# One order of work for all engines, or one order for each, in a hybrid LRU and block-attention layer

## What was changed

Each compute engine gets an order string of its own (PE_ORDER, ACT_ORDER, DVE_ORDER, POOL_ORDER); SyncE follows DVE's. The expansion `rx` moves from DVE to GpSimd, into two buffers, from a bf16 scale. One `mt` transposes the masks of two head pairs, at rows 0 and 64. The w_ada product runs with the loop over kt outside and sums its eight parts on DVE. The constants are loaded in two parts, GATE later, x tiles 2 and 3 behind w_ada's seventh part, and the v columns of w_in ahead of the k columns; tile 1's x goes to three buffers. The step `km` (mean of k) and `gx` (two exponentials of the LRU gate) become steps of their own in the orders. The selection product covers only the past blocks.

```diff
-def make_plan():
-    row, at = rows(), [0] * 64
-    plan = [("ada", 0, 0)] + [("xd", 0, u) for u in range(4)]
...
+def orders():
+    out = []
+    for order, row in zip((PE_ORDER, ACT_ORDER, DVE_ORDER, POOL_ORDER), rows()):
+        at, plan = [0] * len(row), []
+        for c in order:
+            r = ord(c) - 97 if c >= "a" else ord(c) - 39
+            plan.append(row[r][at[r]])
+            at[r] += 1
+        out.append(plan)
+    return out
...
             if k == "ada":
                 w.wait_ge(d_par, "scb")
-                for ft in range(16):
-                    for kt in range(8):
-                        w.wait_ge(ld_ada[kt], 0)
-                        o = e.matmul(wb(st)[:, ft * 2:ft * 2 + 2], WADA[:, kt, ft * 128:(ft + 1) * 128],
-                                     SMB[:, kt:kt + 9:8], start=(kt == 0), stop=(kt == 7))
+                for kt in range(8):
+                    w.wait_ge(ld_ada[kt], 0)
+                    for ft in range(16):
+                        o = e.matmul(wb(st)[:, kt * 32 + ft * 2:kt * 32 + ft * 2 + 2], WADA[:, kt, ft * 128:(ft + 1) * 128],
+                                     SMB[:, kt:kt + 9:8], start=True, stop=True)
...
             elif k == "mt":
-                H, hp = i, i % 4
-                w.wait_ge(d_sel, H // 4)
+                w.wait_ge(d_sel, i // 2)
                 for qt in range(2):
-                    o = e.transpose(w16(st)[0:48, qt * 128:(qt + 1) * 128], UNS[:, qt, hp, :], IDENT)
+                    o = e.transpose(w16(st)[:, qt * 128:(qt + 1) * 128], UNS[:, qt, i % 2, :], IDENT)
...
-            elif k == "rx":
-                c = i * 8
-                w.wait_ge(g_rsc, (n, i))
-                w.wait_ge(p_w, bc_before[n, i])
-                e.tensor_copy(RSXH[:].rearrange("p (a d) -> p a d", d=64), bcast(sm(S_RSC + c, S_RSC + c + 8), [[1, 8], [0, 64]])) \
-                    .then_inc(d_rs.sem, d_rs.tick((n, i)))
...
     def pool(e):
...
-        for c in (3, 4, 2, 5, 0, 1):
+        for c in (4, 3, 2, 5, 0, 1):
...
+            elif k == "rx":
+                w.wait_ge(g_rsc, (n, i))
+                w.wait_ge(p_w, wn("bc", *rx_before(n, i)))
+                e.tensor_copy(RSXH[:, i % 2, :].rearrange("p (a d) -> p a d", d=64),
+                              bcast(RSC[:, i * 8:i * 8 + 8], [[1, 8], [0, 64]])).then_inc(g_rs.sem, g_rs.tick((n, i)))
...
     def sp(e):
...
-        e.dma_start(out=CST, in_=con_d[:, :]).then_inc(ld_con.sem, ld_con.tick(0))
+        e.dma_start(out=CST, in_=con_d[:, 0:258]).then_inc(ld_con.sem, ld_con.tick(0))
...
+        load_x(0, 0)
+        load_x(0, 1)
+        w.wait_ge(ld_ada[6], 0)
+        load_x(0, 2)
+        load_x(0, 3)
+        e.dma_start(out=CST2, in_=con_d[:, 258:NCON]).then_inc(ld_con2.sem, ld_con2.tick(0))
+        w.wait_ge(ld_wi[4], 0)
+        for u in range(3):
+            w.wait_ge(d_hn, (0, u))
+            load_x(1, u)
         e.dma_start(out=GATE[:], in_=bass.AP(bg_d.tensor, 0, [[0, 128], [1, D]])).then_inc(ld_gate.sem, ld_gate.tick(0))
```

More of the change, by code:

```diff
@@ L30, in _consts @@
     c[:, C_TRI:C_TRI + 128] = (k <= q).astype(np.float32)
[L31 to L39, removed]
+    for r0 in (0, 64):
+        for i in range(7):
+            for hl in range(2):
+                c[r0 + 16 + hl * 8 + i, C_ESEL + i * 128 + hl * 64: C_ESEL + i * 128 + hl * 64 + 64] = 1.0
+        for col in (7, 15, 39, 47):
+            c[:, C_ONES4 + r0 + col] = 1.0
+        for r in range(16):
+            hl = r // 8
+            c[r0 + r, C_NBM + hl * 65: C_NBM + hl * 65 + 65] = -1.0
+            c[r0 + 32 + r, C_NBM + hl * 65: C_NBM + hl * 65 + 65] = -1.0
     c[0:64, C_IND2] = 1.0
@@ new lines @@
+PE_ORDER = (
+    "bbabbcchhcichdichhicichdidhrdeierifrsjfslkjeskeglgchgfvigfbjbrrbvdbdlckchsjrrhckvlvhcirisshtffcjrrisshddlrrsksji"
+    "giscrrskulehgucigrrhuusstieugsfcsfhrrbbuussjeekrrbidblsrrsjccsrrhlkrchssuridhscifsrrsthdisccidshrrjchsmsrrhiclsi"
+    "rrshgkmrsieirrssnfsrejuoukrrplgussusrrpfsgfrpqsbgesrrpseotsrsrbbqsrjbsrsrppscchschrrdinrrqslskfsrpdussoprcjhrrqs"
+    "hiclssprrpkprsiuhusrpucrqrsshfisrrpstcsrrpsdhirqsocsrpjsprrhispjpprrssidprrqilkssngsrrsurrssuoqrrssmsprrsulmkspr"
+    "rpseerrpqssgsorgutssrrppuusprrpsfrqsgrprssusrpbsrfsrsjprrqsbnsrrslskrpsresrresruoqssprbrsbrssrsprrjsfrqsrpkslsgr"
+    "rscpshrrppstgrrspiseggrrqssfsoprrscjrshsrpppsrrkcslcrrqssjfsrhpplsrprppshsriicksfsrrhurqsucjrsusrrshukissrrcslds"
+    "idiejchdrrhbdibtsekeldbsbuucicrrhffshjuscrriukcshtsrrilchdidjhgicslrrishckehrrssusuusrriiffjdgusrrslketsggcujhrr"
+    "bsbeesrrsdikrsbsrbuslrrcrchssuhurrsciscstfshrrichdsrrjhisrscsrrhisckfhcidrrlhssjieidisslrrnfsfkguosrrppurprsmsme"
+    "ggrrqssgspuuorrsbteseqprrsbrsbjsrrsbdsprcqskrrpspfhsnrrlsjcrrcsuqssrhorsphdprrpsslickuicrqshsuurprpsfishrrtocirs"
+    "sdppqrrssihcssrrpjcsprsrhkrpqsishrpprslisrgjsirrserrqsnsldsrrksmsuouspmrrpfeprrqssusrsopprrsutrrpssfrqsspprjsrrs"
+    "erssprklrppsgrqssnrrsrsjsrrsurrsoqssrlppskprrsppusrrsuusrrppeqssrsrrsprstosrgsrpsrqsrrsppprsrspprssrprsgsrprqssr"
+    "rssrrsrsurrssuqrrssusrrpssrrsusstuuuu")
@@ new lines @@
+ACT_ORDER = (
+    "aaaabbbbcbababcaccdndnaengeighdjdhfijfbkfefegannccibhbgjbhijnbkmnenebgnnaccihgnnfbhnnidjfjbafkmdnnafbeenngaddhnn"
+    "cinjnbgbnihjbnkcnbnenmcnbbacnngbnnbianfhnndnenndgjlhijfnnknfeennfadnndlnmnngnnbbabnncnhienncjlnbgnnbinhnjnknbnne"
+    "nnmbnncnlbngnngnncinnhnnfnnalnnjnnihjnnddnnfalfnmnnknnenafnnnnengnnnninnhnjddnlnnnnnanngenhnifnnbjnnmfknndffnnel"
+    "nnbgnnahnbnibnngeninnjnhbjneknnbngnnhnnbijccadgbcnncamdhdicjkbbnneeagbnnhbminbjcncgafbinnbhdnnjkaeenngfcnihdmnff"
+    "jbgnnaddnnchnnainbjbnnkbnnbmenabncngnnbnbhebncingndjcnineaehflnnjknndffnfanlnndmdnnnnngncbhnnennibgjnbnlnncnibhn"
+    "jbnknnenmlbnncnnbnngbnnhnninnfgnndnnicnhnjljknnednnnlnnmnnenngnndnhinnfnnnngnnjnlninhnnjnnkndnnnnnnmfnnlnnnnnnnf"
+    "nnnnnnnnnnnnnnnm")
@@ new lines @@
+DVE_ORDER = (
+    "iibbccaddbbccddefefgefehghfefgbgeefbcgfbccgkkghbhtltclkkjmjefitimnjovgpjdddvldnobepfeflitecvmmvfigegtfnonphegofl"
+    "btptglgjhcetufkmmhjugebfjcuugnonkutbjicepifdduultkbkdgdmopelefcthfmeugfhtngeofnoghepiegbfptclfeqfghegfiibtjqggkr"
+    "kluusmtmjcuushtjnnsodjbkspcktdddssoelfetefipgrsbustiefflhgessshgmfmuustufenngcsoiestfgpoessfgspsslgtsglrjtuuiisq"
+    "buqssctkkshhjmmjubsscuustnnsosjpbuscdtsldrstkkuosddsptlsbimmjsefssjgstnokcjjipsnoeflssbstepmelfssisssfgghhiehmtc"
+    "fuunopelfuungeigomgbpkcfletfdgdtbkckmdduugenfeitotfnpulegtubefcgoefpgtfhhljgebigfmcetkftuuugginobpmhtljuinoktpcj"
+    "mjeufddblkcktgddtuehbfmecfuutgenneofghfheptgfhhbleifgoieftpgehfmcglikggtrbjusscustqqknmjjojsbuudctkskddpdltsness"
+    "ofprteefusflssghmetgufemuussiigfnogetssfgpneshhlseftsgfssopgjlgtkrqusuqsthksiiumssnustopsmnslksostsjprtlussssmms"
+    "uuutnnssksootjsssssstjsspptuusuutuuuu")
@@ L106, in rows @@
+POOL_ORDER = (
+    "aaeaaebcbcbcbcbcaabacbcdddabcdbcabecdbbccddabcdbcabcdadbcadbcbdcbcbcdabcbcdbcbcdadaddbcbcdbcbdbaccbdbccdbcdadada"
+    "dddbcdadbcabcbdcbcbcdabcddabcddbcbdcabcbcbcdadbbdccdabdacdadbcbcdbcbcdbcabcbcbcdadadddbcdbcbbccdbcbcdbcbcddddddd"
+    "ddd")
 def rows():
-    qs = [(n, q) for n in range(NT) for q in (4, 5, 6, 7, 0, 1, 2, 3)]
-    cs = [(n, c) for n in range(NT) for c in range(4)]
+    q_ = [(n, q) for n in range(NT) for q in (4, 5, 6, 7, 0, 1, 2, 3)]
     us = [(n, u) for n in range(NT) for u in range(4)]
@@ L111, in rows @@
     late = [H for H in range(64) if (H // 4) % 8 >= 4]
[L112 to L124, removed]
@@ L127, in make_plan, with row @@
-def make_plan():
-    row, at = rows(), [0] * 64
-    plan = [("ada", 0, 0)] + [("xd", 0, u) for u in range(4)]
[L130 to L143, removed]
+    def row(kind, at=us):
+        return [(kind, n, i) for n, i in at]
@@ new lines, in rows @@
+    ada, gate = [("ada", 0, 0)], [("gate", 0, x) for x in range(4)]
+    zqk = [("zk" if q >= 4 else "zq", n, q % 4) for n, q in q_]
+    ss, bc = row("ss", q_), row("bc", q_)
+    nvs = [("nvs", n, h) for n in range(NT) if n % 4 >= 2 for h in range(2)]
+    sel = [("sel", 0, B) for B in range(16) if B % 8 >= 4]
+    mt = [("mt", 0, P) for P in range(32) if (P // 2) % 8 >= 4]
+    es = [("es", H, i0) for H in late for i0 in range(0, (H // 4) % 8, 2)]
+    qk = [("qk", H, g) for H in range(64) for g in range(G0[H], G0[H + 1])]
@@ new lines, in rows @@
+    yt = [("yt", 0, B) for B in range(16)]
+    ou = [("ou", B, x) for B in range(16) for x in range(4)]
+    pe = [ada, row("tr"), zqk, row("zv"), row("zg"), row("zx"), row("zl"), ss, bc, row("cv"), row("gr"), row("gi"), nvs, sel,
+          mt, es, [("cr", 0, H) for H in late], qk, [("pv", H, g) for k, H, g in qk], yt, ou, gate]
+    act = [row("xl"), zqk, row("zv"), row("zg"), row("zx"), row("zl"), row("cv"), row("gr"), row("gi"), row("gx"),
+           [("sq", n, p) for n in range(NT) for p in range(2)], mt, yt, qk]
@@ new lines, in rows @@
+    dve = [ada, row("xl"), row("xn"), row("tr"), zqk, ss, bc, [("km", n, i) for n, i in q_ if i >= 4], row("zx"), row("zl"),
```

(119 more changed lines are left out.)

141 lines of the change are left out of this document (62 added, 79 removed).

## What the kernel has to compute

```python
ada = jax.nn.silu(c) @ w_ada + b_ada
shift, scale, gate = jnp.split(ada, 3, axis=-1)
h = rms_norm(x, norm_g) * (1.0 + scale[:, None, :]) + shift[:, None, :]
z = h @ w_in                                   # 1024 -> 3072
xl, gl, q, k, v, ga = jnp.split(z, cuts, axis=-1)   # 512 each
xl = causal_depthwise_conv(xl, conv_w, conv_b)
y_lru = rg_lru(xl, ...) * jax.nn.silu(gl)      # gates, then a linear recurrence over 2048 positions
q, k = rms_norm(q per head), rms_norm(k per head)   # 8 heads of 64
# each query: its own block of 256 keys (causal) and the 3 past blocks with the largest q . mean(k)
y_att = moba_attention(q, k, v) * jax.nn.silu(ga)
x = x + gate * (concat([y_lru, y_att]) @ w_out)
```

## Baseline

| | |
|---|---|
| time, median of 3 runs | 899.49 us |
| profiled execution, its own time | 903.03 us |
| its span (slowest core) | 901.3 us |
| busy PE, DVE, ACT, GpSimd | 786.2, 634.9, 603.0, 228.2 us |
| PE busy in 0 to 50, 50 to 100 us | 5.26, 37.91 us |
| PE busy in 100 to 850 us | 94.52 + 96.49 + 93.69 + 93.94 + 92.53 + 94.80 + 95.94 in seven stretches of 100 us, 42.44 in the last 50 |
| PE busy in 850 to 901 us | 38.70 us |
| share of the span in the chain that ended last | PE 68%, DVE 9%, issue 8%, ACT 7%, DMA 5%, GpSimd 2% |
| granted TensorE clock of the cores | 0.987 to 0.997 |

### Profiler output for the unedited kernel

The page is one execution under the profiler, slowest core; times in us unless marked ns, Lnnn a source line. Parts: engine busy times, 40 slices in busy tenths (PEclk is TensorE's granted clock), DMA queues, the critical chain, the costliest instruction groups (busy, mean ns, idle before and its releaser), DMA issues.

```text
span 901.3 us, 21021 instructions; the slowest of 8 cores (891.2 to 901.3 us)
## 1 busy us (share of the span) xinstructions
PE 786.2 (87%) x6978; PEld 415.8 (46%) x7088; DVE 634.9 (70%) x1414; ACT 603.0 (67%) x805; POOL 228.2 (25%) x189
## 2 busy tenths in 40 slices
PE   0158899999999999998999999899999999997986
PEld 0133344444555545555555444454445555554442
DVE  1045488787887868768767878787967878767544
ACT  1112657758767767688889666668776787878871
POOL 6013224323421323111122333322510133111010
PEclk9999999999999999999999999999999999999899
DMA  8999505431104003122200322033112020111103
GB/s 192 188 168 188 101 25 125 110 117 50 48 25 141 3 25 95 48 95 72 71 3 32 111 71 95 25 117 95 49 33 87 25 70 27 44 52 48 49 24 118
DMA packets 24377, 68.91 MB, mean 76 GB/s; under 512 B 2129, under 2 KB 8273, under 8 KB 24274
## 3 DMA queue, kind: packets, MB, share of 16 engines
q1 hardware_dynamic: 14402, 52.11, 17.3%
q0 software_dynamic: 9872, 15.47, 11.6%
HBM read 66.25 MB, written 16.78 MB: 92 GB/s over the span
## 4 chain that ended last, share of the span: by engine, by line
PE 68%; DVE 9%; issue 8%; ACT 7%; DMA 5%; POOL 2%; DVEq 0%; ACTq 0%; another core or an unknown queue 0%; POOLq 0%; SPq 0%
PE W L360 21%; PE W L501 11%; PE W L369 10%; PE OB L481 6%; PE S L459 6%; DMA KV<-w_ada 4%; ACT PT L589 3%; PE W L388 3%; PE W L431 2%; PE W L380 1%; PE W L408 1%; POOL PT L882 1%; PE W L352 1%; DVE OT L841 1%; DVE HT L642 1%
## 5 line engine op out<-in xcount | busy, mean ns | idle before, releaser
L589 ACT ACTIVATE PT<-S 128x1024 bf16<-128x1024 f32 x224 | 222.8, 1020 | 36.2 <-PE S L460 33.7
L360 PE MATMUL W<-HT,WI 128*128 128x512 bf16 x986 | 235.3, 382 | 11.7 <-DVE HT L642 3.3
L873 POOL TENSOR_TENSOR SM<-SM 128x8 f32<-128x8 f32 x64 | 114.5, 1791 | 197.3 <-DVE SM L654 194.3
L882 POOL TENSOR_TENSOR PT<-PT,CB 128x512 bf16<-128x512 bf16 x64 | 78.8, 1231 | 287.9 <-ACT PT L585 287.7
L360 PEld LDWEIGHTS W<-HT,WI 128*128 128x128 bf16 x1024 | 94.0, 98 | 116.5 <-issue 19.2
L481 PE MATMUL OB<-KV,PT 128*128 128x65 bf16 x2176 | 110.3, 194 | 18.5 <-ACT PT L589 11.0
L369 PE MATMUL W<-WI,HT 128*128 128x512 bf16 x490 | 118.1, 382 | 5.2 <-DVE HT L642 0.9
L481 PEld LDWEIGHTS OB<-KV,PT 128*128 128x128 bf16 x2176 | 90.0, 98 | 66.2 <-issue 46.8
L369 PEld LDWEIGHTS W<-WI,HT 128*128 128x128 bf16 x512 | 46.7, 98 | 57.5 <-issue 9.2
L841 DVE TENSOR_TENSOR OT<-W,GATE 128x512 f32<-128x512 f32 x64 | 44.2, 690 | 38.6 <-PE W L501 35.1
L501 PE MATMUL W<-WO,YL 128*128 128x512 bf16 x239 | 65.2, 391 | 3.2 <-issue 1.3
(11 more groups left out here) (126 smaller groups left out, 1269.9 us busy)
## 6 DMA issues: line engine op xcount, KB each, us to landing
X<-x SPq DMA_DIRECT2D x63, 512.0 KB, 4.2
out<-X SPq DMA_DIRECT2D x32, 512.0 KB, 2.7
WI<-w_in POOLq DMA_DIRECT2D x6, 1024.0 KB, 57.8
KV<-w_ada POOLq DMA_DIRECT2D x8, 512.0 KB, 26.2
WO<-w_ada POOLq DMA_DIRECT2D x8, 256.0 KB, 81.7
WO<-w_out POOLq DMA_DIRECT2D x1, 2048.0 KB, 20.0
QP<-con SPq DMA_DIRECT2D x1, 670.0 KB, 6.4
GATE<-bg SPq DMA_DIRECT2D x1, 512.0 KB, 11.0
```

What stands on the lines that cost most here:

```text
L360: o = e.matmul(wb(st)[:, :], WI[:, kt, ft * 128:(ft + 1) * 128], HT[:, kt, :], start=(kt == 0), stop=(kt == 7))
L589: e.activation(PT[:, g % 2, :], S[g % 2][:, :], AF.Exp).then_inc(a_ex.sem, a_ex.tick(g))
L873: e.tensor_tensor(sm(S_RSC + c, S_RSC + c + 8), sm(S_SSQS + c, S_SSQS + c + 8), bcast(sm(S_NHALF), [[0, 8]]), ALU.pow).then_inc(g_rsc.sem, ...
L882: e.tensor_tensor(p, p, bcast(TRI, [[0, 2], [0, 2], [1, 128]]), ALU.mult).then_inc(g_tri.sem, g_tri.tick(H))
```

## Timing with the edit

The edit saved 5.3% of the run time.

The changed kernel takes 851.22 us (median of 4 runs) against 899.29 us: a ratio of 0.9465, with a 95% interval of 0.9447 to 0.9484. That is 48.1 us less, outside the predicted range.

What follows compares the result with a forecast made beforehand. The prediction took the kernel to be bound by TensorE after its first 58 us. From 899.5 us it took 4 (start), 3 (mask transposes and evictions) and 8 (reordering): 884.5, given as 885 us, range 868 to 902 us.

Steps and rivals of the forecast that it cites:

- The term of 8 us: After the start: an order of its own for each engine wins back 8 us of TensorE's 58 us idle.
- Many small dependences that any order meets: TensorE's idle time after 100 us: most of the 58 us stays under any order, so only 8 us come back.
- The start: Before the projections: w_ada some 7 us earlier, shorter last product, k columns later (about 6.7 us); projections at about 54 us.
- the 4 us: Gain at the start: projections begin at about 54 us instead of 58.07 us.
- The paired mask transposes: Later in the kernel: 32 mask transposes and 16 evictions disappear, about 3 us of PE.
- The way to a longer time: GpSimd's expansion at 1231 ns against 516, 79 us more, delays broadcasts and eats the reordering's gain: about 903 us.

## Looking back

### Why the prediction was wrong

**The main cause.** The 48.1 us come from the four separate orders, fitted to each other. With all other parts of the change but the old single order the kernel took 912.69 us, 11.6 more than the kernel before beside it, and with the new orders 851.22: the orders give 61.5 us, the rest takes away 11.6. Part of the 61.5 is that the old order had no room for the expansion on GpSimd: with the expansion back on VectorE as well the old order took 896.25 us, 45.0 more than the kernel after. Of the 61.5, 22.8 are lookahead: TensorE now issues 153 score products g ahead of the value product g-2, and with each of them put right behind it the kernel took 874.05 us. The other engines' orders matter too. With VectorE's sorted by TensorE's the kernel took 896.57 us, with ScalarE's 909.88. But with only the steps that ScalarE shares with TensorE sorted it took 863.69, so 46.2 of ScalarE's 58.7 us are the places of its own steps (LRU gates, squares of x), which had moved ahead of exponentials, and only 12.5 the sequence that it shares with TensorE. For VectorE this was not told apart. These prices overlap and can't be added. Beyond the old one a single order was tried once, made from TensorE's new sequence without the lookahead, and took 949.35 us; whether a better one exists is open. (The kernel before took 901.14 us beside the old-order kernel and 899.29 beside the kernel after, which is why 61.5 - 11.6 is not 48.1. Taken by the ratios to the kernel before beside each, the 61.5, 22.8, 58.7 and 12.5 are 60.0, 20.7, 54.4 and 10.5.)

**The step that failed: how much there was to gain.** The prediction took 58 us of PE idle time after 100 us as all that reordering could reach, and gave it 8 of them. A busy row of PE includes about 0.16 us that overlaps with what follows, so short gaps don't show as idle time. Counted on core 1 by the time from each group of matmuls to the next, less what the group takes when streamed, PE lost 120.6 us from 62 us on, where the profile shows 50.4 us of idle time; the change took away 41.0. The term of 8 us should have been about 38: the 41.0 less the 3.0 before the mask transposes, which the prediction counts by themselves.

**The reason given for the 8 us was wrong too.** "Many small dependences that any order meets": the new orders avoid a good part of them. Under the old order an engine could be seen standing at one step while a later one was ready: with the old order over the new work, GpSimd stood 3.84 us at a mask product that waited for an exponential, with the scale to be expanded ready behind it, and TensorE then waited 1.00 us. And no score product g was issued before the value product g-2, where now 153 are. VectorE waited 21.3 us for ScalarE's squares before (from 100 to 800 us) and 11.6 after.

**The start: right until the last step.** w_ada was done 6.5 us earlier (7 predicted), its last product took 0.57 us (0.4 predicted, from 3.37). The k columns of w_in, loaded behind the v columns, then took it back, as expected, but more so: PE waited 8.24 us for them, until 57.45 us instead of the predicted 54. The x tiles 2 and 3 and the second part of the constants, issued at 32.4 to 33.4 us, shared the full DMA engines meanwhile; how much of the wait is theirs was not tested. Between the slowest cores of the two kernels 0.6 us was left of the 4 us, on the mean of the eight cores 1.9.

**The paired mask transposes: in line, not measured by themselves.** 3 us of PE's work were predicted, and what PE lost ahead of these transposes went from 3.3 to 0.3 us on core 1. All that is not an order and not the expansion gave 6.8 us in the old order (896.25 us against 903.05), the start and these transposes among it.

**The way to a longer time: right mechanism, for the order of before.** The prediction named the longer path over GpSimd, with the expansion behind other work of that engine. It costs 691 ns there, not 1231, and in the old order PE waited 20.0 us for it, where it had waited 4.1 for VectorE; moving it back to VectorE gave 16.4 us. The new orders absorb it: PE loses 3.6 us before the broadcasts, where it lost 26.7 in the old order. What the prediction did not see is that the same reordering that it held for small would pay for this too.

### What to carry to other kernels

When TensorE looks busy nearly all the time (87% here), measure what is left by the starts of its groups against their streamed pace, not by its idle time: on core 1 120.6 us stood where 50.4 showed. In this kernel a single order for all engines made them wait at steps that weren't ready, and kept products from being issued ahead of the one that frees their reader's buffer. Give each engine its own order, and fit them together, because one of them moved alone (the lookahead put into TensorE's part of the old order: 20.2 us slower) can make it worse. Before work is moved to a slower engine, see that the order leaves the longer path room (16.4 us here where it did not), and keep a ScalarE function of another table behind the exponentials that TensorE waits for (five places, 18.9 us).

### What the runs showed of the hardware

A root between exponentials held ScalarE for 3.71 us (1.28 + 1.15 + 1.28 in the kernel with ScalarE's order sorted by TensorE's), of which 1.15 are the root. The Trainium skill, "ScalarE: Activation LUTs", section "What ACT_TABLE_LOAD costs", gives about 1283 ns for the load, and the trace has 1283 in every row. The same section adds a drain of some 1380 ns for each switch. Here none is seen: the copy ahead of the load ended at 487.02 us, the load began at 487.03, and the root at 488.33.

The granted TensorE clock fell with the stalls: 0.992 to 0.998 on the cores of the kernel after, 0.987 to 0.997 before, 0.971 to 0.979 with ScalarE's order sorted by TensorE's. Stretches of that last kernel, from 450 us on (busy us and counts of PE, PEld, DVE, ACT, POOL, then granted clock, DMA share, GB/s):

```profile
450.00:550.00 100.00, 91.86 (x773) 47.93 (x770) 69.74 (x152) 72.72 (x97) 31.39 (x29) 0.98 0.16 54
550.00:650.00 100.00, 89.35 (x732) 46.40 (x731) 72.72 (x152) 66.15 (x90) 38.66 (x34) 0.97 0.26 85
...
750.00:850.00 100.00, 93.47 (x984) 52.29 (x980) 73.76 (x163) 81.55 (x99) 19.38 (x16) 0.95 0.15 50
```

As an estimate, 705 us of streamed work at 0.973 instead of 0.996 take 17 us more (705 / 0.973 - 705 / 0.996): part of the 58.7 us of that run may be clock and not waiting. That fewer stalls cause the higher clock was not tested by itself.
